# Token attention of a two-block model: the causal term moved from the matrix engine to VectorE, diagonal blocks first, weights used two steps later

## The chip, the cores and the metric

The kernel runs on one core of a Trainium2 chip. The time is device microseconds of one execution; the number that is compared is the median over runs of the same program. The engines are named as the profile names them: PE is TensorE (PEld its weight loads), DVE is VectorE, ACT is ScalarE, POOL is GpSimd, SP is SyncE, which issues the transfers.

## The reference, cut to what matters

Two model blocks run one after the other on 1024 tokens of width 1024. The change lies in the second block, in the causal attention over tokens of its first layer (12 heads, 64 + 32 query and key features, 64 value features):

```python
def one_block(args):
    q_blk, blk = args
    sc = jnp.einsum('bqhd,bkhd->bhqk', q_blk, k, preferred_element_type=jnp.float32) * scale
    q_pos = blk * Q_BLOCK + jnp.arange(Q_BLOCK)
    mask = k_pos[None, :] <= q_pos[:, None]
    sc = jnp.where(mask[None, None], sc, -jnp.inf)
    p = jax.nn.softmax(sc, axis=-1).astype(v.dtype)
    return jnp.einsum('bhqk,bkhd->bqhd', p, v)
```

The last 32 features of a query are turned by its position first (`t1 * cos - t2 * sin`, `t1 * sin + t2 * cos`).

## The kernel before, in words

The whole program is one straight run of stages. The token attention is one of them, from about 2409 to 2820 us of the profiled span. It is written by `attention` (line 2957), which is called once with `causal` true for the 12 token heads and twice, with other arguments, for an attention over 256 memory rows; only the causal call is touched by the change.

**Work of one head `u`.** (1) `project` (L3655, its products at L285): the head's keys, values and queries come out of 30 products of rounded operands, into two pairs of PSUM banks. ACT copies them out (`take`: L3686 to L3691; L3687 writes the rounded queries), and DVE turns the last 32 query features: two products of a PSUM operand with the table `rot` (L3270, L3271), their sum (L3272, both operands in SBUF) into the exact queries, and a copy of that sum into the rounded queries `q_rounded` (L3273). ACT rounds the next slot of weights (L268) and POOL makes the remainder of that slot (L277, both operands in SBUF). (2) `turn_values` (L3680): the values are turned by 16 small products. (3) `maxima` (L3129, L3132): rounded scores of 128 queries against all keys up to their diagonal, plus a rounded causal term, for each of 8 query blocks; DVE takes their maxima (L3241). They need the rounded queries and keys. (4) `to_rows` (L3144), a negation on DVE (L3285) and two transfers bring the maxima into the 97th row of the exact queries. (5) Exact scores (L3178) are keys of one block of 128 against 512 queries or what is left of them above the diagonal; on a diagonal block a second product, identity times a causal mask in float32 (L3182), adds the causal term in the same bank. ACT takes the exponential (L3223) into one of four buffers `pr`. (6) `weigh` (L3112) multiplies values by these weights into bank 6 or 7, where the left out half of the rows collects the sum of weights. (7) DVE divides (`normalise`: L3254, L3255). POOL multiplies finished pairs of heads by a gate (L3702) and makes a remainder (L3724, both operands in SBUF) in every second head.

**Order.** All of it is an order written out by hand, `seq`: for each head S(u), the steps (5) and (6), then R(u+1), which is (4), then P(u+2), which is (1). Inside S(u) stand (2) and (3) for head u+1. The queues of each engine are in order and wait on counts. S(u) has 12 steps, one per block of scores: four for the first 512 queries (key blocks 0 to 3, all on the diagonal, 512, 384, 256 and 128 columns wide), eight for the second 512 (key blocks 0 to 3, full, then 4 to 7 on the diagonal). On PE a step `n` is: wait until the exponential of step n-2 has left its bank (banks 4 and 5 alternate), scores, on the diagonal the mask product, in step 1 `turn_values(u+1)`, then `weigh(n-1)`, then in steps 2 to 9 one of the 8 `maxima(u+1, b)`. After step 11 come `to_rows(u+1)` and `weigh` of the last step. The first maxima wait for ACT and DVE to have taken out the queries of head u+1 (`evacuated`, L3124 to L3127).

On DVE the order was, for each head: the four instructions of the turn in P, right behind the projection; in S two maxima of the next head, `normalise(u, 0)`, six maxima; then the negation in R, then `normalise(u, 1)`.

Of the kernel before, what the change touches and what calls it, by code (L numbers as in the profile page):

```python
# [24 lines left out]
ALU = mybir.AluOpType  # L25
AX = mybir.AxisListType

P = 128
# [126 lines left out]
def build(nc, a):  # L155
    ctx = ExitStack()
    with ctx:
# [40 lines left out]
        def sem_again(name):  # L198

            return spare.pop(0) if spare else sem(name)  # L200
# [2756 lines left out]
        def attention(iters, U, dq, keys_n, scale, q_of, k_of, v_of, out_of, sfx, rounded, project=None, gating=None):  # L2957
# [43 lines left out]
            if causal:  # L3001
                steps = [(u, t, s) for u in range(U) for t in range(2) for s in range(4 * t + 4)]
                last = lambda t: 4 * t + 3
            else:
                steps = [(u, t, s) for u in range(U) for t in range(2) for s in range(keys_n // P)]
                last = lambda t: keys_n // P - 1
            step_at = {st: n for n, st in enumerate(steps)}
            span = lambda t, s: (max(HALF * t, P * s) if causal else HALF * t, HALF * (t + 1))
            base, b_s, b_o, b_p, b_do = pe_done.n, pe_s.n, pe_o.n, act_p.n, dve_o.n
# [9 lines left out]
            with ExitStack() as scope:  # L3019
# [4 lines left out]
                if causal:  # L3024

                    neg = sb_in(scope, "att_neg" + sfx, [CH, 2, P])
                    row_out = nc.dram_tensor("att_rows", (2, CH * P), F32, kind="Internal").ap()
                    row_s, row_in = sem_again("att_rows_written"), sem_again("att_rows_loaded")

                def looped(eng, body):  # L3030
# [6 lines left out]
                with nc.Block() as block:  # L3037
# [41 lines left out]
                    def _(pe):  # L3079
                        def body(i):  # L3080
                            reached = {"act": -1, "dve": -1}

                            def reads_of(e, value):

                                if value > reached[e]:
                                    reached[e] = value
                                    pe.wait_ge(free[e].sem, val(i, after[e][-1], value))
# [15 lines left out]
                            def weigh(n):  # L3103
                                u, t, s = steps[n]
                                lo, hi = span(t, s)
                                g = 2 * u + t

                                pe.wait_ge(act_p.sem, val(i, len(steps), b_p + n + 1))
                                if s == 0 and (g >= 2 or i is not None):

                                    pe.wait_ge(dve_o.sem, val(i, 2 * U, b_do + g - 1))
                                nc.tensor.matmul(ps[:, 6 + t, lo - HALF * t:HALF], v_of(u, s), pr[:, n % 4, 0:hi - lo],  # L3112
                                                 start=(s == 0), stop=(s == last(t))).then_inc(pe_o.sem, 1)

# [32 lines left out]
                            for kind, u in seq:  # L3147
# [17 lines left out]
                                if kind == "S":  # L3165
# [33 lines left out]
                    def _(act):  # L3199
# [5 lines left out]
                        def body(i):  # L3205
                            for kind, u in seq:
# [7 lines left out]
                                if kind == "S":  # L3214
                                    for n, (u2, t, s) in enumerate(steps):
                                        if u2 != u:
                                            continue
                                        lo, hi = span(t, s)
                                        act.wait_ge(pe_s.sem, val(i, len(steps), b_s + n + 1))
                                        if n >= 4 or i is not None:  # L3220
# [4 lines left out]
                                        if causal and u + 1 < U and n == step_at[(u, 0, 1)]:  # L3225
                                            take_part(i, "V", u + 1)
                                        if causal and u % 2 == 0 and n == step_at[(u, 1, 4)]:
                                            gating.high(act, u // 2)
# [5 lines left out]
                    def _(dve):  # L3234
# [25 lines left out]
                        def body(i):  # L3260
                            late = None
                            if i is not None:
                                link.loop(i, dve_links)
                            for kind, u in seq:
                                if kind == "P":

                                    j = at[("Q", u, 0)]
                                    dve.wait_ge(pe_done.sem, val(i, J, base + j + 1))
                                    q_ = q_of(u)[64:96]
                                    nc.vector.tensor_tensor(q_, pair[j % 2][64:96], rot[64:96], ALU.mult)  # L3270
                                    link(nc.vector.tensor_tensor(t_b[64:96], pair[j % 2][96:128], rot[96:128], ALU.mult))  # L3271
                                    link(nc.vector.tensor_tensor(q_, q_, t_b[64:96], ALU.add))  # L3272
                                    nc.vector.tensor_copy(rounded(u)[0][64:96], q_).then_inc(dve_free.sem, 1)  # L3273

                                    dve.wait_ge(dve_free.sem, val(i, after["dve"][-1], b_e["dve"] + after["dve"][j]))
                                if kind == "A":
# [13 lines left out]
                                if kind == "S":  # L3290
                                    between = range(2) if causal and u + 1 < U else ()
                                    for b in between:
                                        take_maxima(i, u + 1, b)
# [20 lines left out]
            if causal:  # L3314
                stream["slot"] += U * iters
                over([(row_s, 16 * U), (row_in, 16 * U)])

# [829 lines left out]
```

## Time and profile before

| what | us |
|---|---|
| median of 3 runs | 3370.74 (3360.85 to 3375.93) |
| profiled execution, its own time | 3378.57 |
| span of that execution in the profile | 3376.4 |
| PE busy in the span | 3083.4 (91%) |
| DVE busy | 1305.8 (39%) |
| ACT busy | 974.6 (29%) |
| POOL busy | 808.8 (24%) |
| mean granted clock of TensorE | 0.941 of 2.4 GHz |

The profiled execution is 7.83 us above the median of the runs, and its span is 2.17 us short of its own time. Busy time is what an engine spent inside instructions; a matrix instruction's end is modelled and runs somewhat past the start of the next. "Idle before" is the time that an engine stood still ahead of an instruction, with the one that released it.

### The profile page before, as it was taken

Reading aid. Unit: us, or ns where it says so; the run is one execution under the profiler, and the core shown is the slowest. Engines: PE = TensorE matmul, PEld = TensorE weight load, DVE = VectorE, ACT = ScalarE, POOL = GpSimd, SP = SyncE. Lnnn points to the kernel's source line nnn. Section 1 sums busy time; section 2 is a strip of 40 time slices with the busy share of each in tenths; the row PEclk is TensorE's granted clock in tenths of the full one; section 3 lists DMA queues with packets and bytes.
Section 4 is the critical chain, followed back from the end, with each engine's and each line's share of the span. In section 5 each row is a group of like instructions: output and inputs, shape, how many; then the busy total and the mean of one; then the engine's idle time right before and its main releaser. Section 6 shows DMA issues by size and latency. Waiting matters only on the chain. (4 is left out here: it accounts for less than half of the span.)

```text
span 3376.4 us, 33623 instructions
## 1 busy us (share of the span) xinstructions
PE 3083.4 (91%) x14024; PEld 2306.9 (68%) x14024; DVE 1305.8 (39%) x1342; ACT 974.6 (29%) x1262; POOL 808.8 (24%) x380
## 2 busy tenths in 40 slices
PE   8899999999989798899999999898699999888896
PEld 3677777877766476688888787676466666666555
DVE  5153111333426443300000245321656663539455
ACT  3232222212133123311111344231234341336212
POOL 1223111215332122312121345331021111223100
PEclk9999999999989898899999999998799999899898
DMA  9311111252132342111111233312100001120201
GB/s 353 135 51 63 50 50 56 106 174 76 63 138 80 109 167 71 48 50 47 46 45 48 75 125 112 103 56 78 56 20 13 19 20 69 56 75 32 91 13 50
DMA packets 76486, 261.01 MB, mean 77 GB/s; under 512 B 8049, under 2 KB 12385, under 8 KB 75329
## 3 DMA queue, kind: packets, MB, share of 16 engines
q1 hardware_dynamic: 76352, 259.13, 21.8%
q8 instruction: 97, 1.59, 0.2%
q14 instruction: 37, 0.30, 0.0%
HBM read 207.10 MB, written 51.99 MB: 77 GB/s over the span
## 5 line engine op out<-in xcount | busy, mean ns | idle before, releaser
L277 POOL TENSOR_TENSOR w_lo_sb<-raw_w_sb,w_hi_sb 128x1024 fp32r<-128x1024 f32 x231 | 577.9, 2503 | 2061.6 <-ACT w_hi_sb L268 2061.5
L268 ACT ACTIVATE w_hi_sb<-raw_w_sb 128x1024 fp32r<-128x1024 f32 x231 | 243.1, 1052 | 437.7 <-PE ps L285 401.6
L285 PE MATMUL ps<-merged_parts_hi_sb,w_hi_sb 128*128 128x512 f32 x832 | 335.3, 403 | 23.0 <-PEq L500 12.5
L285 PE MATMUL ps<-merged_parts_lo_sb,w_hi_sb 128*128 128x512 f32 x832 | 330.6, 397 | 0.0
L285 PE MATMUL ps<-h_hi_sb,w_hi_sb 128*128 128x512 f32 x720 | 295.7, 411 | 17.7 <-PEq L872 10.7
L285 PE MATMUL ps<-h_lo_sb,w_hi_sb 128*128 128x512 f32 x720 | 288.8, 401 | 0.0
L285 PE MATMUL ps<-merged_parts_hi_sb,w_lo_sb 128*128 128x512 f32 x832 | 275.3, 400 | 0.0
L285 PE MATMUL ps<-h_hi_sb,w_lo_sb 128*128 128x512 f32 x720 | 245.4, 401 | 0.0
L285 PE MATMUL ps<-z_lo,w_hi_sb 128*128 128x512 f32 x512 | 207.3, 405 | 0.0
L285 PEld LDWEIGHTS ps<-merged_parts_hi_sb,w_hi_sb 128*128 128x128 f32 x832 | 158.2, 190 | 67.3 <-issue 19.0
L2732 DVE TENSOR_TENSOR ffn_hidden_sb<-ffn_hidden_sb,ps 128x1024 f32 x20 | 24.4, 1221 | 431.6 <-PE ps L285 431.6
L285 PEld LDWEIGHTS ps<-merged_parts_hi_sb,w_lo_sb 128*128 128x128 f32 x832 | 158.3, 190 | 39.3
L285 PEld LDWEIGHTS ps<-merged_parts_lo_sb,w_hi_sb 128*128 128x128 f32 x832 | 158.4, 190 | 38.8 <-issue 0.5
L285 PE MATMUL ps<-z_hi,w_hi_sb 128*128 128x512 f32 x384 | 162.5, 423 | 19.1 <-PEq L872 5.6
L285 PEld LDWEIGHTS ps<-h_hi_sb,w_hi_sb 128*128 128x128 f32 x720 | 137.9, 192 | 56.2 <-issue 21.5
L285 PEld LDWEIGHTS ps<-h_hi_sb,w_lo_sb 128*128 128x128 f32 x720 | 137.9, 192 | 33.6
L285 PEld LDWEIGHTS ps<-h_lo_sb,w_hi_sb 128*128 128x128 f32 x720 | 138.1, 192 | 32.5 <-issue 1.0
L285 PE MATMUL ps<-hid_hi_sb,w_hi_sb 128*128 128x512 f32 x352 | 141.5, 402 | 7.6 <-DVE hid_lo_sb L2827 7.6
L285 PE MATMUL ps<-hid_hi_sb,w_lo_sb 128*128 128x512 f32 x352 | 140.3, 398 | 0.0
L285 PE MATMUL ps<-hid_lo_sb,w_hi_sb 128*128 128x512 f32 x352 | 139.3, 396 | 0.0
L285 PE MATMUL ps<-z_hi,w_lo_sb 128*128 128x512 f32 x384 | 135.2, 406 | 0.0
L3178 PE MATMUL ps<-qh_sb,kh_sb 97*128 97x512 f32 (+3 forms) x288 | 122.8, 508 | 13.1 <-DMA qh_sb<-att_rows 10.4
(571 smaller groups left out, 5579.2 us busy)
## 6 DMA issues: line engine op xcount, KB each, us to landing
raw_w_sb<-in_w SPq DMA_DIRECT2D x231, 512.0 KB, 3.2
ada_w_sb<-in_ada SPq DMA_DIRECT2D x48, 512.0 KB, 6.7
inbox_sb<-gates_out SPq DMA_DIRECT2D x24, 512.0 KB, 4.1
gates_out<-outbox_sb SPq DMA_DIRECT2D x16, 512.0 KB, 2.6
inbox_sb<-sums_out SPq DMA_DIRECT2D x16, 512.0 KB, 4.7
spilled_sum<-x_sb SPq DMA_DIRECT2D x32, 256.0 KB, 2.0
x_sb<-spilled_sum SPq DMA_DIRECT2D x2, 4096.0 KB, 13.7
x_sb<-in_x SPq DMA_DIRECT2D x4, 1024.0 KB, 11.7
```

What stands on the lines that cost most here:

```text
L268: nc.scalar.activation(w_hi[:, n % RING].rearrange("p t m -> p (t m)"), raw_w[:, n % RAW], ACT.Copy).then_inc(w_rounded.sem, 1)
L277: nc.gpsimd.tensor_tensor(w_lo[:, n % RING].rearrange("p t m -> p (t m)"), raw_w[:, n % RAW], flat_hi, ALU.subtract).then_inc(w_split.sem, 1)
L285: mm = nc.tensor.matmul(o, wt, xs, start=start and part == 0 and xs is x_hi, stop=stop and part == 1)
L2732: return nc.vector.tensor_tensor(late[:, tile], late[:, tile], src, ALU.mult)
L3178: mm = nc.tensor.matmul(ps[:, 4 + n % 2, 0:hi - lo], k_of(u)[0:dq + 1, s * P:(s + 1) * P], q_of(u)[0:dq + 1, lo:hi], start=True, stop=not ...
```

## The change

In the causal call alone: the mask product of PE on diagonal blocks goes. In its place DVE adds the mask (`causal_term`) to the first 128 columns of the scores in their PSUM bank and counts `causal_s`, on which ACT's exponential of that step now waits. So that the eight diagonal blocks are steps 0 to 7, the blocks of the second half are taken in the order 4, 5, 6, 7, 0, 1, 2, 3; the last step is now a full one. `weigh` is issued two steps behind its scores instead of one, and behind the step's maxima instead of ahead of them. On DVE the turn of the queries (`turn_queries`) leaves P, for all heads from the third on, and stands in S of the head before, behind the second causal term; its last instruction is no longer a copy of the sum, but the sum is formed twice, first into the rounded queries. Maxima are taken one behind each causal term from the third on, and `normalise(u, 0)` comes behind six of them, not two.

```diff
-                steps = [(u, t, s) for u in range(U) for t in range(2) for s in range(4 * t + 4)]
-                last = lambda t: 4 * t + 3
+                blocks = ((0, 1, 2, 3), (4, 5, 6, 7, 0, 1, 2, 3))
+                steps = [(u, t, s) for u in range(U) for t in range(2) for s in blocks[t]]
+                begins = lambda t: 4 * t
+                last = lambda t: 3
...
+                            behind = 2 if causal else 1
...
-                                        diag = causal and s >= 4 * t
-                                        mm = nc.tensor.matmul(ps[:, 4 + n % 2, 0:hi - lo],
-                                                              k_of(u)[0:dq + 1, s * P:(s + 1) * P],
-                                                              q_of(u)[0:dq + 1, lo:hi], start=True, stop=not diag)
-                                        if diag:
-                                            mm = nc.tensor.matmul(ps[:, 4 + n % 2, 0:P], ident, C("mask_kq"),
-                                                                  start=False, stop=True)
-                                        mm.then_inc(pe_s.sem, 1)
+                                        nc.tensor.matmul(ps[:, 4 + n % 2, 0:hi - lo],
+                                                         k_of(u)[0:dq + 1, s * P:(s + 1) * P],
+                                                         q_of(u)[0:dq + 1, lo:hi], start=True, stop=True
+                                                         ).then_inc(pe_s.sem, 1)
                                         if causal and u + 1 < U and n - mine[0] == 1:
                                             turn_values(u + 1)
-                                        if n > mine[0]:
-                                            weigh(n - 1)
                                         if causal and u + 1 < U:
                                             if 2 <= n - mine[0] < 2 + CH:
                                                 maxima(u + 1, n - mine[0] - 2)
+                                        if n - mine[0] >= behind:
+                                            weigh(n - behind)
+                                    if causal:
+                                        weigh(mine[-2])
                                     if causal and u + 1 < U:
                                         to_rows(u + 1)
                                     weigh(mine[-1])
...
-                                        act.wait_ge(pe_s.sem, val(i, len(steps), b_s + n + 1))
+                                        if on_diagonal[n]:
+                                            act.wait_ge(*causal_s.at(diagonals[n]))
+                                        else:
+                                            act.wait_ge(pe_s.sem, val(i, len(steps), b_s + n + 1))
...
+                            def turn_queries(u):
+                                j = at[("Q", u, 0)]
+                                dve.wait_ge(pe_done.sem, base + j + 1)
+                                q_ = q_of(u)[64:96]
+                                nc.vector.tensor_tensor(q_, pair[j % 2][64:96], rot[64:96], ALU.mult)
+                                link(nc.vector.tensor_tensor(t_b[64:96], pair[j % 2][96:128], rot[96:128], ALU.mult))
+                                link(nc.vector.tensor_tensor(rounded(u)[0][64:96], q_, t_b[64:96], ALU.add))
+                                nc.vector.tensor_tensor(q_, q_, t_b[64:96], ALU.add).then_inc(dve_free.sem, 1)
+                                dve.wait_ge(dve_free.sem, b_e["dve"] + after["dve"][j])
+
+                            def causal_term(n):
+                                dve.wait_ge(pe_s.sem, b_s + n + 1)
+                                nc.vector.tensor_tensor(ps[:, 4 + n % 2, 0:P], ps[:, 4 + n % 2, 0:P], C("mask_kq"), ALU.add
+                                                        ).then_inc(causal_s.sem, 1)
...
+                                if kind == "P" and u < 2:
+                                    turn_queries(u)
...
+                                    if causal:
+                                        for j in range(CH):
+                                            causal_term(step_at[(u, 0, 0)] + j)
+                                            if 1 < u + 1 < U and j == 1:
+                                                turn_queries(u + 1)
+                                            if u + 1 < U and j >= 2:
+                                                take_maxima(i, u + 1, j - 2)
                                     normalise(i, u, 0)
-                                    if between:
-                                        for b in range(2, CH):
+                                    if causal and u + 1 < U:
+                                        for b in range(CH - 2, CH):
                                             take_maxima(i, u + 1, b)
```

## Rows read from the trace of the kernel before

**Rows 1.** Section 1 of the page: busy time, share of the span, instructions.

```profile
PE 3083.4 (91%) x14024; PEld 2306.9 (68%) x14024; DVE 1305.8 (39%) x1342; ACT 974.6 (29%) x1262; POOL 808.8 (24%) x380
```

**Rows 2.** Table by stretch, one head: us, busy PE, PEld, DVE, ACT, POOL, PEclk.

```profile
2580.00:2611.75 31.75, 30.57 (x134) 20.56 (x133) 20.72 (x17) 13.01 (x20) 3.05 (x1) 1.00 0.05 18
```

**Rows 3.** Timeline of TensorE in one head (start, duration, idle before and its releaser).

```profile
2579.99 1.02 PE L3178 MATMUL ps<-qh_sb,kh_sb 97*128 97x512 f32 x2
...
2582.03 2.00 PE L3680 MATMUL ps<-cst_sb,vt_sb 64*128 64x64 f32 x16
...
2583.96 1.13 PE L3112 MATMUL ps<-att_p_t_sb,vh_sb 128*128 128x512 f32 x2
...
2584.92 0.60 PE L3178 MATMUL ps<-qh_sb,kh_sb 97*128 97x256 f32 x2
...
2585.36 0.38 PE L3182 MATMUL ps<-cst_sb 128*128 128x128 f32 x2
...
2585.58 0.81 PE L3112 MATMUL ps<-att_p_t_sb,vh_sb 128*128 128x384 f32 x2
...
2586.88 0.30 PE L3129 MATMUL ps<-k_rounded_sb,q_rounded_sb 96*128 96x128 f32 x1 [0.49 <-DVE q_rounded_sb L3273]
...
2594.30 0.56 PE L3129 MATMUL ps<-k_rounded_sb,q_rounded_sb 96*128 96x512 f32 x2 [0.69 <-DVE att_max_t_sb L3241]
...
2611.73 0.59 PE L3178 MATMUL ps<-qh_sb,kh_sb 97*128 97x512 f32 x1
```

**Rows 4.** Timeline of VectorE in the same head.

```profile
2580.26 1.22 DVE L3270 TENSOR_TENSOR qh_sb<-ps,rot_sb 32x1024 f32<-32x1024 f32 x1 [2.98 <-PE ps L285]
...
2584.01 2.72 DVE L3273 CAST q_rounded_sb<-qh_sb 32x1024 fp32r<-32x1024 f32 x1
```

**Rows 5.** Timeline of ScalarE in the same head.

```profile
2582.96 0.95 ACT L3223 ACTIVATE att_p_t_sb<-ps 128x512 f32<-128x512 f32 x2
```

**Rows 6.** Timeline of GpSimd over the token attention.

```profile
2554.41 2.79 POOL L3724 TENSOR_TENSOR z_lo<-z_sb,z_hi 128x1024 fp32r<-128x1024 f32 x1
...
2583.14 3.05 POOL L277 TENSOR_TENSOR w_lo_sb<-raw_w_sb,w_hi_sb 128x1024 fp32r<-128x1024 f32 x1 [3.38 <-ACT w_hi_sb L268]
```

**Rows 7.** VectorE groups by shape in the token attention (busy us, mean ns).

```profile
L3241 DVE TENSOR_REDUCE att_max_t_sb<-ps 128x1 f32<-128x128 f32 x12 | 3.5, 292 | 20.0 <-PE ps L3132 20.0
...
L3661 DVE CAST k_rounded_sb<-kh_sb 32x1024 fp32r<-32x1024 f32 x1 | 0.7, 684 | 0.0
```

**Rows 8.** Timelines of VectorE and GpSimd around 2211 and 3013 us.

```profile
2211.12 1.23 DVE L3571 TENSOR_TENSOR rope_ang_sb<-ps,rot_sb 32x1024 f32<-32x1024 f32 x1
...
2212.38 2.13 DVE L3572 TENSOR_TENSOR kh_sb<-kh_sb,rope_ang_sb 32x1024 f32<-32x1024 f32 x1
...
2211.02 2.41 POOL L277 TENSOR_TENSOR w_lo_sb<-raw_w_sb,w_hi_sb 128x1024 fp32r<-128x1024 f32 x1 [7.75 <-ACT w_hi_sb L268]
...
3013.46 5.95 DVE L3875 SCALAR_TENSOR_TENSOR lru_xc_sb<-lru_raw_sb,vec_sb,lru_xc_sb 128x1024 f32<-128x1024 f32 x3
...
3013.53 3.47 POOL L277 TENSOR_TENSOR w_lo_sb<-raw_w_sb,w_hi_sb 128x1024 fp32r<-128x1024 f32 x1 [15.95 <-ACT w_hi_sb L268]
```

**Rows 9.** Timeline of TensorE: three idle stretches that ended.

```profile
2158.56 0.80 PE L285 MATMUL ps<-h_hi,w_hi_sb 128*128 128x512 f32 x1 [2.64 <-POOL h_lo L2907]
...
2798.02 0.67 PE L3178 MATMUL ps<-qh_sb,kh_sb 97*128 97x512 f32 x1 [2.62 <-issue]
...
2821.48 0.77 PE L285 MATMUL ps<-z_hi,w_hi_sb 128*128 128x512 f32 x1 [5.62 <-PEq L872]
```

**Rows 10.** Table by stretch (columns of rows 2): the time behind those three.

```profile
2158.60:2162.00 3.40, 3.40 (x8) 2.73 (x9) 0.00 (x0) 0.00 (x0) 1.14 (x1) 0.50 0.07 25
...
2798.00:2805.00 7.00, 6.98 (x28) 4.48 (x29) 1.95 (x3) 2.34 (x5) 0.00 (x0) 1.00 0.01 2
...
2821.50:2827.50 6.00, 6.00 (x14) 4.80 (x15) 2.28 (x2) 1.06 (x1) 0.00 (x0) 0.50 1.06 411
```

More of the change, by code:

```diff
@@ L3001, in attention @@
             if causal:
-                steps = [(u, t, s) for u in range(U) for t in range(2) for s in range(4 * t + 4)]
-                last = lambda t: 4 * t + 3
+                blocks = ((0, 1, 2, 3), (4, 5, 6, 7, 0, 1, 2, 3))
+                steps = [(u, t, s) for u in range(U) for t in range(2) for s in blocks[t]]
+                begins = lambda t: 4 * t
+                last = lambda t: 3
             else:
                 steps = [(u, t, s) for u in range(U) for t in range(2) for s in range(keys_n // P)]
+                begins = lambda t: 0
                 last = lambda t: keys_n // P - 1
             step_at = {st: n for n, st in enumerate(steps)}
+            on_diagonal = [causal and s >= 4 * t for _, t, s in steps]
+            diagonals = [sum(on_diagonal[:n + 1]) for n in range(len(steps))]
             span = lambda t, s: (max(HALF * t, P * s) if causal else HALF * t, HALF * (t + 1))
@@ L3028, in attention @@
                     row_s, row_in = sem_again("att_rows_written"), sem_again("att_rows_loaded")
+                    causal_s = sem_again("att_scores_causal")
                 def looped(eng, body):
@@ L3108, in weigh @@
                                 pe.wait_ge(act_p.sem, val(i, len(steps), b_p + n + 1))
-                                if s == 0 and (g >= 2 or i is not None):
+                                if s == begins(t) and (g >= 2 or i is not None):
                                     pe.wait_ge(dve_o.sem, val(i, 2 * U, b_do + g - 1))
                                 nc.tensor.matmul(ps[:, 6 + t, lo - HALF * t:HALF], v_of(u, s), pr[:, n % 4, 0:hi - lo],
-                                                 start=(s == 0), stop=(s == last(t))).then_inc(pe_o.sem, 1)
+                                                 start=(s == begins(t)), stop=(s == last(t))).then_inc(pe_o.sem, 1)
                             def turn_values(u):
@@ L3226, in body @@
                                             take_part(i, "V", u + 1)
-                                        if causal and u % 2 == 0 and n == step_at[(u, 1, 4)]:
+                                        if causal and u % 2 == 0 and n == step_at[(u, 1, 0)]:
                                             gating.high(act, u // 2)
@@ L3263, in body @@
                                 link.loop(i, dve_links)
-                            for kind, u in seq:
[L3265 to L3275, printed above, removed]
+                            def turn_queries(u):
[11 more added lines that the diff above has]
+                                                        ).then_inc(causal_s.sem, 1)
+                            for kind, u in seq:
+                                if kind == "P" and u < 2:
+                                    turn_queries(u)
                                 if kind == "A":
@@ L3290, in body @@
                                 if kind == "S":
-                                    between = range(2) if causal and u + 1 < U else ()
-                                    for b in between:
-                                        take_maxima(i, u + 1, b)
+                                    if causal:
[5 more added lines that the diff above has]
+                                                take_maxima(i, u + 1, j - 2)
                                     normalise(i, u, 0)
-                                    if between:
-                                        for b in range(2, CH):
+                                    if causal and u + 1 < U:
+                                        for b in range(CH - 2, CH):
                                             take_maxima(i, u + 1, b)
@@ L3315, in attention @@
                 stream["slot"] += U * iters
-                over([(row_s, 16 * U), (row_in, 16 * U)])
+                over([(row_s, 16 * U), (row_in, 16 * U), (causal_s, diagonals[-1])])
         def memory_branch(layer, qm, Z, pairs=None, behind=(), pairs_scope=None):
```

## The prediction

> **What bounds the kernel now.** I read the page first, then the stretch of the token attention in the table by stretch, then one head of it engine by engine. The page: PE is busy 91% of the span, DVE 39% [rows 1]. One head takes 31.75 us, from the first score product of one to that of the next (2579.99 to 2611.73) [rows 3], and PE is busy for 30.57 of it at a granted clock of 1.00, the upper level, 2.4 GHz [rows 2]. So ten of the twelve heads are PE work end to end, and a microsecond saved or lost on PE is one of the kernel's time. PE stands still twice in a head: 0.49 us ahead of the first maxima, until DVE has the rounded queries, and 0.69 us ahead of the fifth, until DVE has read an earlier one [rows 3]. All times below count from the head's first score product.
>
> **What is removed.** A mask product takes 0.22 us (2585.36 to 2585.58) [rows 3]; eight per head are 1.76 us. The second idle stretch goes too: six maxima now stand ahead of the division that held them up, so 0.69 us more. On DVE the copy at the end of the queries' turn goes, 2.72 us [rows 4].
>
> **What is added on DVE.** No row shows a sum in PSUM of a PSUM operand and a mask. The nearest is a reduction of the same 128 x 128 tile, 0.29 us [rows 7]; below it cannot be much, above it I allow 0.4. I take 0.29. Eight per head are 2.3 us on an engine that is busy 20.72 of 31.75 [rows 2]; they cost the path only where something waits. Behind the causal term is the exponential, but with the weights used two steps later a full step of PE work covers that chain (0.27 us from PE to DVE as at 2580.26 [rows 4], 0.29, then 0.6 for the exponential, against a score and a weigh of 0.9 us each). I cost it at nothing; without that cover it would be some 0.3 us in each of four narrow steps.
>
> **What is moved, and this decides.** The turn of the next head's queries began at 0.27, right behind the projection (2580.26) [rows 4]. Now it stands behind the second causal term. The first two scores without their masks end at 2.04 - 2 x 0.22 = 1.60 (2579.99 to 2582.03) [rows 3]; 0.27 later the causal term, 0.29, and the turn starts at 2.18. Its instructions are 1.25 us apart (2580.26 to 2584.01 for three) [rows 4]. The two products end at 4.68 and the first sum could end at 5.90, the second at 7.15.
>
> But both sums have both operands in SBUF, and POOL is then in its remainder (L277), from 3.15 on (2583.14) [rows 6]. The same three operations stand once more in the trace, beside that same POOL instruction: the product with a PSUM operand took 1.23 us, the sum with two SBUF operands 2.13, ending 1.08 us after POOL's end at 2213.43 [rows 8]. So the first sum ends 1.08 after POOL. Alone POOL takes 2.41 [rows 8] and ends at 5.56; first sum 6.64, second sum 7.89. In five of the ten heads POOL has a further remainder (L3724) queued directly behind, as at 2554.41 [rows 6]. Three DVE operations in a row with two SBUF operands, beside one of POOL, took 5.95 us, and POOL's 3.47 [rows 8]: POOL got in behind the first of them, and the second waited for it. So in these heads L3724 gets in between the two sums: second sum at 6.64 + 2.41 + 1.08 = 10.13.
>
> The Trainium skill, SBUF — State Buffer, section Who interferes with whom, says that a VectorE instruction with two SBUF inputs contends with a GpSimd instruction that reads SBUF, and that the second to issue is blocked until the first ends; the trace agrees (2.13 against 1.23). Against the new last instruction speaks VectorE: DVE Perf Modes, section The perf-mode tier table: a float32 copy in SBUF runs in a double-rate mode, a sum of two tensors does not. The trace agrees where nothing else runs, 0.68 us for the copy of that shape [rows 7]; by that alone the swap would cost 0.54 us a head, while the copy that goes took 2.72 in its place.
>
> The first maxima follow DVE by 0.15 (2586.73 to 2586.88) [rows 3, 4]: at 8.04, in five heads at 10.28. Before, they ran at 6.89, and PE had by then also done the weigh products of the first two steps (0.96, from 2583.96 to 2584.92 [rows 3], and three quarters of it, 0.72) and three masks. Now both weigh products stand behind the maxima. The balance of a head is 8.04 - 6.89 = 1.15 later, plus 1.68 still to do, minus five masks (1.10), minus 0.69: **+1.04 us**; in the other five heads 2.24 more, **+3.28**. Ten heads: +21.6 us. Were nothing blocked, 7.30 in place of 8.04 gives +0.30 a head.
>
> **The clock.** The third score waits for the first exponential, which ACT starts at 2.97 (2582.96) [rows 5]; it ends near 4.2, and PE is then idle for 3.8 or 6.1 us, ten times. After idle stretches of 5.62 and 2.64 us [rows 9] the granted clock fell to 0.50, the level of 1.2 GHz, for 6.0 and 3.4 us of work [rows 10], which loses half of that, 3.0 and 1.7 us; after one of 2.62 us it stayed at 1.00 [rows 9, 10]. So each stretch costs from nothing to 3.0 us. I take 1.7 for the shorter (nearest to 2.64) and 3.0 for the longer: 5 x 1.7 + 5 x 3.0 = +23.5 us.
>
> **Start, first and last head.** In the first two turns the sum ends 1.08 after POOL where the copy ended 0.54 after it (2586.73 against 2583.14 + 3.05) [rows 4, 6]: +1.1. The first head's S has no turn in it: -1.76 - 0.69. The last has no maxima, and its third score waits some 0.6 for the causal term and the exponential: -1.16. Together -2.5. SP's and POOL's queues are not moved; the transfers of the maxima's row get a full weigh product and the projection as cover, as before.
>
> **Sum.** 21.6 + 23.5 - 2.5 = +42.6 us. The profiled execution took 3378.57 us, 7.83 above the median; the sum is a difference within it, and I set it on the median: 3370.74 + 42.6 = 3413 us.
>
> **The rivals.** (a) *Only one of the two costs comes*: the sums pass beside POOL, but the clock falls (10 x 0.30 + 17 - 2.5 = +17.5, 3388), or the sums wait but the clock holds (+19, 3390). For it: the stretch of 2.62 us that left the clock alone; against it: all the waits here are longer. (b) *Neither*: +0.5, 3371. (c) *Faster*: the rounded queries are there when PE gets to the first maxima, so that masks and both idle stretches go: 10 x (1.76 + 0.49 + 0.69) + 2.5 = -32, 3339 us. It is decided by one point: whether DVE ends the turn before about 4.0 us. For it, the turn is 1.5 us shorter (four times 1.25 against 6.47); against it, it starts 1.9 later, and PE gets to the maxima without two weigh products. (d) *The reordering does nothing, as the exponentials were covered before*: only the masks count, that is (b) with less; it is in (b).
>
> **How the numbers follow.** Forecast 0.61 (3395 to 3424), (a) 0.17, (b) and (d) 0.08, (c) 0.08; 0.06 for what I do not see. About 0.5%, 17 us, is what a measurement here can tell from no change. Slower by more than that, above 3388: the forecast, most of (a) and half of the unseen, 0.78. Within: the rest of (a) and (b), 0.14. Faster: (c), 0.08. The range leaves out (b), (c) and half of the unseen: 3374 to 3424; its lower end takes in (a) and a bit of run to run scatter (the three runs span 15 us), its upper end 1.1 us more per head.
>
> **What would show it.** In the profile after: a head of about 35 to 37 us, by turns shorter and longer; PE idle ahead of the first maxima for 3.8 and 6.1 us, released by DVE's second sum; DVE's sums at over 2 us each while POOL is busy; a granted clock of 0.50 behind these stretches; no products at the mask's line; the causal term near 0.29 us. Wrong it is if the idle stretch ahead of the first maxima is under 1 us, or if the clock stays at 1.00 through the heads.

## The result and the profile after

The changed kernel takes 3405.93 us (median of 4 runs, 3404.91 to 3411.37); the kernel before, run beside it, 3373.34 (4 runs, 3360.85 to 3377.93). The ratio is 1.0109, 95% interval 1.0092 to 1.0127: about 1.1% slower. Predicted were 3413 us, a range of 3374 to 3424, and slower with 0.78.

The predicted sum, +42.6 us, was one for the stage. I take the stage from the first product of the first head's projection to the first product of the output projection behind the last head. The table by stretch gives it for the kernel before (us, then busy time of PE, PEld, DVE, ACT and POOL, granted clock, share of the transfers, GB/s):

```profile
2409.49:2821.48 411.99, 375.81 (x1584) 252.74 (x1585) 248.99 (x205) 151.66 (x235) 71.97 (x26) 0.96 0.06 23
```

and for the changed kernel, with a short head, a long head, the low clock in each, then the start of the first head and of the last:

```profile
2401.20:2855.89 454.69, 384.03 (x1393) 248.28 (x1393) 281.34 (x301) 150.59 (x235) 69.05 (x26) 0.86 0.06 21
2586.29:2620.86 34.57, 30.89 (x117) 20.07 (x116) 22.37 (x25) 12.91 (x20) 2.35 (x1) 0.90 0.04 16
2620.86:2657.91 37.05, 31.34 (x117) 20.21 (x116) 24.40 (x25) 11.96 (x19) 8.03 (x3) 0.86 0.04 15
2592.00:2598.80 6.80, 4.54 (x11) 2.92 (x12) 3.40 (x6) 0.66 (x2) 0.00 (x0) 0.51 0.20 77
2626.00:2636.20 10.20, 5.34 (x13) 3.21 (x13) 6.00 (x6) 0.66 (x2) 3.64 (x2) 0.51 0.15 51
...
2444.10:2456.10 12.00, 11.97 (x33) 8.12 (x34) 1.91 (x6) 2.35 (x5) 0.72 (x1) 0.52 0.00 0
2831.00:2837.80 6.80, 6.75 (x11) 3.41 (x12) 3.23 (x6) 1.47 (x3) 0.00 (x0) 0.51 0.00 0
```

The stage went from 411.99 to 454.69 us, +42.7. Heads alternate between 34.6 and 37.05 us, against 31.75 [rows 3], and the granted clock of the stage fell from 0.96 to 0.86. PE issues 192 products fewer in the program (14024 before [rows 1], 13832 after), and its busy time in the stage rose all the same, by 8.2 us: at 0.51, the lower level of 1.2 GHz, two weigh products of 512 columns take 2.02 us (L3122 at 2594.72), against 1.02 at the upper level (2609.06). The medians moved by less, +32.6 us, because the rest of the program, which the change doesn't touch, is not equally long from one execution to the next: span less stage is 2964.4 us in the profiled execution before, 2950.2 after, and 2941.2 to 2958.5 in the eight runs below. The kernel before alone ran between 3354.13 and 3377.93 us in 20 runs; against the medians of the 16 that stood beside the experiments (3367.31 and 3361.96) the changed kernel's 3405.93 lies 38.6 and 44.0 us higher, though it was not run beside those. So I compare stages and heads below, and times only where several runs stand behind them.

The page's first section of the changed kernel (busy time, share, instructions; [rows 1] before):

```profile
PE 3076.6 (90%) x13832; PEld 2292.3 (67%) x13832; DVE 1338.5 (39%) x1438; ACT 973.7 (29%) x1262; POOL 806.1 (24%) x380
```

The groups that the change made or moved (busy us, mean ns, idle before and its releaser):

```profile
L3284 DVE TENSOR_TENSOR qh_sb<-qh_sb,att_tb_t_sb 32x1024 f32<-32x1024 f32 x12 | 28.8, 2400 | 0.4
L3289 DVE TENSOR_TENSOR ps<-ps,cst_sb 128x128 f32<-128x128 f32 x96 | 28.7, 299 | 113.7 <-PE ps L3187 113.2
...
L3283 DVE TENSOR_TENSOR q_rounded_sb<-qh_sb,att_tb_t_sb 32x1024 fp32r<-32x1024 f32 x12 | 22.8, 1904 | 0.4
...
L3139 PE MATMUL ps<-k_rounded_sb,q_rounded_sb 96*128 96x512 f32 (+2 forms) x144 | 69.8, 541 | 52.2 <-DVE qh_sb L3284 52.1
```

The causal term (L3289) takes 0.299 us. The first maxima (L3139) waited 52.1 us in all for the second sum (L3284): once 5.25 us in front of the first head, five times 3.67 and five times 5.70. The wait for VectorE's reading of the maxima, 0.69 us a head [rows 3], is gone.

The timeline of the changed kernel: the waits of a short head and of a long one (DVE, POOL, PE, compare [rows 3, 4, 6]), and the start of the last head:

```profile
2590.82 2.04 DVE L3283 TENSOR_TENSOR q_rounded_sb<-qh_sb,att_tb_t_sb 32x1024 fp32r<-32x1024 f32 x1
2592.90 1.22 DVE L3284 TENSOR_TENSOR qh_sb<-qh_sb,att_tb_t_sb 32x1024 f32<-32x1024 f32 x1
...
2589.44 2.35 POOL L277 TENSOR_TENSOR w_lo_sb<-raw_w_sb,w_hi_sb 128x1024 fp32r<-128x1024 f32 x1 [3.38 <-ACT w_hi_sb L268]
...
2594.26 0.45 PE L3139 MATMUL ps<-k_rounded_sb,q_rounded_sb 96*128 96x128 f32 x1 [3.67 <-DVE qh_sb L3284]
...
2625.40 2.04 DVE L3283 TENSOR_TENSOR q_rounded_sb<-qh_sb,att_tb_t_sb 32x1024 fp32r<-32x1024 f32 x1
2627.47 3.25 DVE L3284 TENSOR_TENSOR qh_sb<-qh_sb,att_tb_t_sb 32x1024 f32<-32x1024 f32 x1
...
2624.01 2.35 POOL L277 TENSOR_TENSOR w_lo_sb<-raw_w_sb,w_hi_sb 128x1024 fp32r<-128x1024 f32 x1 [32.22 <-ACT w_hi_sb L268]
2626.31 3.33 POOL L3747 TENSOR_TENSOR z_lo<-z_sb,z_hi 128x1024 fp32r<-128x1024 f32 x1
...
2630.86 0.45 PE L3139 MATMUL ps<-k_rounded_sb,q_rounded_sb 96*128 96x128 f32 x1 [5.70 <-DVE qh_sb L3284]
...
2829.04 3.36 DVE L3265 RECIPROCAL att_rec_t_sb<-ps 64x512 f32<-64x512 f32 x1 [0.78 <-PE ps L3122]
...
2831.05 4.33 PE L3187 MATMUL ps<-qh_sb,kh_sb 97*128 97x512 f32 x6 [2.04 <-issue]
2832.43 0.68 DVE L3266 TENSOR_TENSOR z_sb<-ps,att_rec_t_sb 64x512 f32<-64x512 f32 x1
2833.18 0.30 DVE L3289 TENSOR_TENSOR ps<-ps,cst_sb 128x128 f32<-128x128 f32 x1
```

Short head, started at 2586.29: the first sum ends at 2592.86, 1.07 us after POOL's L277 (2591.79); the second takes a plain 1.22; the first maxima come 7.97 us into the head. Long head, started at 2620.86: the first sum ends 1.08 after L277 (2626.36), the second 1.08 after L3747 (2629.64), and the maxima come at 10.00. L3747 is queued directly behind L277 and gets in between the two sums.

### The profile page after: what moved, and what is told of

It reads as the page before. It is cut to its first block and busy times, and to the rows that moved or that the text cites. A ratio compares the mean times of both kernels' runs of the same rounds, so it can differ in the third digit from the quotient of the medians.

```text
span 3404.9 us, 33335 instructions
## 1 busy us (share of the span) xinstructions
PE 3076.6 (90%) x13832; PEld 2292.3 (67%) x13832; DVE 1338.5 (39%) x1438; ACT 973.7 (29%) x1262; POOL 806.1 (24%) x380
## 5 line engine op out<-in xcount | busy, mean ns | idle before, releaser
L277 POOL TENSOR_TENSOR w_lo_sb<-raw_w_sb,w_hi_sb 128x1024 fp32r<-128x1024 f32 x231 | 570.8, 2472 | 2067.1 <-ACT w_hi_sb L268 2066.9
L285 PEld LDWEIGHTS ps<-h_lo_sb,w_hi_sb 128*128 128x128 f32 x720 | 137.7, 191 | 32.2 <-issue 1.0
L3122 PE MATMUL ps<-att_p_t_sb,vh_sb 128*128 128x512 f32 (+3 forms) x288 | 139.2, 575 | 0.0
L3187 PE MATMUL ps<-qh_sb,kh_sb 97*128 97x512 f32 (+3 forms) x288 | 126.8, 532 | 12.7 <-DMA qh_sb<-att_rows 10.5
```

What stands on the lines that cost most here:

```text
L277: nc.gpsimd.tensor_tensor(w_lo[:, n % RING].rearrange("p t m -> p (t m)"), raw_w[:, n % RAW], flat_hi, ALU.subtract).then_inc(w_split.sem, 1)
L285: mm = nc.tensor.matmul(o, wt, xs, start=start and part == 0 and xs is x_hi, stop=stop and part == 1)
L3187: nc.tensor.matmul(ps[:, 4 + n % 2, 0:hi - lo], k_of(u)[0:dq + 1, s * P:(s + 1) * P], q_of(u)[0:dq + 1, lo:hi], start=True, stop=True).the ...
```

## The experiments

| run | stage, us | granted clock | heads, us | ahead of the first maxima, us | time, us (runs) |
|---|---|---|---|---|---|
| before | 411.99 | 0.96 | 31.75 | 0.49 | see the text |
| after | 454.69 | 0.86 | 34.6 / 37.05 | 3.67 / 5.70 | 3405.93 (4) |
| x1 | 435.87 | 0.88 | 34.1 | 2.88 | 3396.17 (1) |
| x2 | 430.00 | 0.94 | 32.2 / 34.2 | 0.58 / 0.90 | 3373.27 (1) |
| x3 | 412.01 | 0.93 | 31.43 | 0.65 | 3365.34 (1) |
| x4 | 392.11 | 0.93 | 29.37 | 0.61 | 3341.80 (5) |
| x5 | 440.17 | 0.90 | 31.4 to 34.3 / 35.2 to 36.4 | 2.81 / 4.84 | 3391.98 (1) |
| x6 | 457.03 | 0.85 | 34.6 / 37.07 | 3.67 / 5.70 | 3409.54 (1) |
| x7 | 434.08 | 0.88 | 34.1 | none; 2.70 ahead of the third score | 3389.48 (1) |
| x8 | 391.94 | 0.94 | 29.37 | 0.60 | 3340.38 (5) |

The kernel before took 3367.31 us beside x1 to x4 (8 runs) and 3361.96 beside x5 to x8 (8 runs). Heads are the second to the tenth. Two heads of x2, three of x3 and four each of x4 and x8 are 0.5 to 1.4 us longer than the table says: in these the clock fell once for 3.4 us.

### Do the sums wait for GpSimd? (x1)

The second product of the turn goes into the PSUM bank that it reads, so each sum has one operand in PSUM; nothing is moved.

```diff
-nc.vector.tensor_tensor(q_, pair[j % 2][64:96], rot[64:96], ALU.mult)
-link(nc.vector.tensor_tensor(t_b[64:96], pair[j % 2][96:128], rot[96:128], ALU.mult))
-link(nc.vector.tensor_tensor(rounded(u)[0][64:96], q_, t_b[64:96], ALU.add))
-nc.vector.tensor_tensor(q_, q_, t_b[64:96], ALU.add).then_inc(dve_free.sem, 1)
+link(nc.vector.tensor_tensor(q_, pair[j % 2][64:96], rot[64:96], ALU.mult))
+t_ = pair[j % 2][64:96]
+link(nc.vector.tensor_tensor(t_, pair[j % 2][96:128], rot[96:128], ALU.mult))
+link(nc.vector.tensor_tensor(rounded(u)[0][64:96], q_, t_, ALU.add))
+nc.vector.tensor_tensor(q_, q_, t_, ALU.add).then_inc(dve_free.sem, 1)
```

> The changed kernel, but the second product of the query turn is written back into its PSUM bank, so that neither sum has two operands in SBUF; nothing else differs. Theory (both sums wait for POOL): the sums take 1.2 us each in every head, PE is idle ahead of the first maxima for about 3.1 us in all ten heads instead of 3.67 and 5.70, the heads become alike at about 33.7 us (34.57 and 37.06 in the changed kernel), and the stage, from the first projection product to the first product behind it, falls from 454.7 to about 433 us. Rival (POOL plays no part, the turn is late by its place alone): idle stretches and heads stay as in the changed kernel, stage 455.

The timeline of x1 in one head:

```profile
2584.91 1.22 DVE L3283 TENSOR_TENSOR q_rounded_sb<-qh_sb,ps 32x1024 fp32r<-32x1024 f32 x1
2586.16 1.22 DVE L3284 TENSOR_TENSOR qh_sb<-qh_sb,ps 32x1024 f32<-32x1024 f32 x1
...
2583.49 2.35 POOL L277 TENSOR_TENSOR w_lo_sb<-raw_w_sb,w_hi_sb 128x1024 fp32r<-128x1024 f32 x1 [3.38 <-ACT w_hi_sb L268]
...
2587.53 0.45 PE L3139 MATMUL ps<-k_rounded_sb,q_rounded_sb 96*128 96x128 f32 x1 [2.88 <-DVE qh_sb L3284]
```

The first sum now starts while L277 runs (to 2585.84) and takes 1.22 us; so does the second. The wait is 2.88 us in all ten heads, and short and long heads are no more: 0.79 and 2.82 us of waiting were contention. (Expected were a wait of 3.1 us and a stage of 433.) GpSimd gains too: its L3747 takes 2367 ns on average here, 3188 in the changed kernel. What stays, 2.88 us and the low clock behind it, is the place of the turn.

### What does the low clock cost? (x2)

In each of these waits TensorE runs products whose results nobody reads, into a bank that is free then; the outputs don't depend on them.

```diff
+if causal and 1 < u + 1 < U and n - mine[0] == 2:
+    evacuated("act", ("V", u + 1, 0))
+    for _ in range(5 if u % 2 else 3):
+        nc.tensor.matmul(pair[at[("V", u + 1, 0)] % 2][:, 0:HALF], ident, C("sel"), start=True, stop=True)
 if causal and u + 1 < U:
     if 2 <= n - mine[0] < 2 + CH:
         maxima(u + 1, n - mine[0] - 2)
```

> The changed kernel with three or five extra products of 512 columns (identity times a constant, into a bank that the second maxima overwrite) in the idle stretch ahead of the first maxima of each of the ten heads. Theory (the clock takes its own share): the granted clock stays at 1.00 through the heads, the heads fall to about 32.8 and 35.0 us, the stage from 454.7 to about 436 us, though PE does more work. Rival (the wait alone is the cost, the clock's share is small): heads within 0.5 us of 34.57 and 37.06, or longer by the extra products.

A short and a long head of x2 by stretch, columns as above:

```profile
2569.57:2601.78 32.21, 31.46 (x124) 19.73 (x122) 22.27 (x25) 12.89 (x20) 2.35 (x1) 1.00 0.05 17
2601.78:2636.00 34.22, 33.15 (x128) 20.48 (x126) 24.30 (x25) 11.95 (x19) 8.03 (x3) 1.00 0.05 16
```

The sums are as late as they were, but the granted clock is 1.00, and the heads are 2.35 and 2.83 us shorter, the stage 24.7: that is the clock's share, predicted at 23.5. The expectation of this run had put it at some 19 us (a stage of 436).

### Both costs at once (x3)

Both edits, with two of the extra products in place of three or five.

```diff
-    for _ in range(5 if u % 2 else 3):
+    for _ in range(2):
```

> Both at once: sums with one operand in PSUM, and two extra products in the idle stretch. Theory (late place, contention and clock add up): only the late place is left, which is worked out at +0.3 us a head: heads of about 32.0 us, stage about 417 us (412.0 in the kernel before, 454.7 in the changed one). Rival (a further cost that is not on the list, such as the causal term on VectorE): heads over 33 us at a clock of 1.00.

A head of x3 by stretch:

```profile
2570.04:2601.47 31.43, 30.61 (x121) 19.35 (x120) 21.47 (x25) 12.90 (x20) 2.35 (x1) 1.00 0.05 18
```

With neither cost the head is 31.43 us, 0.3 shorter than before, and the stage, 412.01, is that of the kernel before. So the two costs are the whole loss of the stage; what the change saves in a head, the masks' 1.76 us and the two old waits (0.49 and 0.69), goes into the 2.9 us that the turn comes too late. Expected were heads of 32.0 us and a stage of 417. Three heads and the ends still had a low clock: the ten heads together are 1.6 us shorter than before, start, first and last head 1.6 us longer.

### The turn split, weights ahead of maxima (x4)

The two products of the turn go back behind the projection, where the kernel before had them; the sums stay behind the second causal term, with an operand in PSUM; and `weigh` stands ahead of the maxima.

```diff
+def turn_products(u):
+    j = at[("Q", u, 0)]
+    dve.wait_ge(pe_done.sem, base + j + 1)
+    link(nc.vector.tensor_tensor(q_of(u)[64:96], pair[j % 2][64:96], rot[64:96], ALU.mult))
+    link(nc.vector.tensor_tensor(pair[j % 2][64:96], pair[j % 2][96:128], rot[96:128], ALU.mult))
...
+if kind == "P":
+    turn_products(u)
...
-if causal and u + 1 < U:
-    if 2 <= n - mine[0] < 2 + CH:
-        maxima(u + 1, n - mine[0] - 2)
 if n - mine[0] >= behind:
     weigh(n - behind)
+if causal and u + 1 < U:
+    if 2 <= n - mine[0] < 2 + CH:
+        maxima(u + 1, n - mine[0] - 2)
```

> The changed kernel with the two products of the turn back behind the projection, only the sums behind the second causal term and with one operand in PSUM, and in each step the weigh product ahead of the maxima. Theory (what was lost is the late turn, and the masks off PE are worth 1.76 us a head): PE idle ahead of the first maxima under 1.2 us, clock 1.00, heads about 29.7 us, stage about 389 us, time about 3350 us, 0.7% under the kernel before. Rival (the causal term on VectorE costs what the masks cost on PE): heads of 31 us or more, time within 0.3% of the kernel before.

One head of x4 by stretch:

```profile
2622.45:2651.82 29.37, 28.57 (x117) 18.68 (x116) 21.32 (x25) 13.03 (x20) 2.36 (x1) 1.00 0.06 19
```

and the timeline of its start:

```profile
2623.98 1.24 DVE L3280 TENSOR_TENSOR ps<-ps,rot_sb 32x1024 f32<-32x1024 f32 x1
2625.26 0.50 DVE L3291 TENSOR_TENSOR ps<-ps,cst_sb 128x128 f32<-128x128 f32 x2
2625.78 1.22 DVE L3285 TENSOR_TENSOR q_rounded_sb<-qh_sb,ps 32x1024 fp32r<-32x1024 f32 x1
2627.04 1.22 DVE L3286 TENSOR_TENSOR qh_sb<-qh_sb,ps 32x1024 f32<-32x1024 f32 x1
...
2628.41 0.30 PE L3139 MATMUL ps<-k_rounded_sb,q_rounded_sb 96*128 96x128 f32 x1 [0.61 <-DVE qh_sb L3286]
```

The sums end at 5.81 us of the head, and the first maxima wait 0.61. The head is 29.37 us, 2.4 below the kernel before, which the masks (1.76) and the second wait (0.69) account for. Four of the nine heads are 0.8 to 1.3 us longer, as the clock fell there; expected were a clock of 1.00 and a stage of 389 us, and it is 392.1. What the new order alone would give with the masks left on PE was not run. The time is 3341.80 us, 0.9934 of before (0.9909 to 0.9959): the offload pays once its wait is out of the way.

### Order alone (x5) and the price of the causal term (x6)

x5 is the changed kernel with nothing but the last part of x4's diff, `weigh` ahead of the maxima. x6 adds every causal term twice:

```diff
+link(nc.vector.tensor_tensor(ps[:, 4 + n % 2, 0:P], ps[:, 4 + n % 2, 0:P], C("mask_kq"), ALU.add))
 nc.vector.tensor_tensor(ps[:, 4 + n % 2, 0:P], ps[:, 4 + n % 2, 0:P], C("mask_kq"), ALU.add
                         ).then_inc(causal_s.sem, 1)
```

> The changed kernel with one edit of order on TensorE: in each step of a head the weighting product stands ahead of the next head's maxima. Theory: the first maxima wait for the end of the turn of queries on VectorE, whose place in time this edit does not move; one weighting product of 512 columns (some 0.85 us) now runs inside the wait, so the waits of 3.67 and 5.70 us become about 2.8 and 4.85 us, the heads 33.6 and 36.1 us or a little less if the low clock is shorter, and the stage 454.7 - 10 x 0.9, about 445 to 446 us. Rival: what TensorE waits for moves with its own order (a bank that comes free late, an earlier product); then the waits stay at 3.7 and 5.7 us and the stage at 453 to 456 us.

> The changed kernel with each of its 96 causal terms added twice, by two dependent instructions of about 0.30 us. Theory: the causal terms lie beside TensorE's work at every place but ahead of the turn of queries, and there GpSimd's hold on the sums, not VectorE's own queue, sets the end: both sums end about 1.1 us behind GpSimd's instruction as they do now. So the waits ahead of the first maxima stay within 0.3 us of 3.67 and 5.70 us, the heads within 0.4 us of 34.5 and 37.05 us, the stage 455 to 459 us (454.7 now). Rival 1: the two terms ahead of the turn shift it by their length; the waits grow by 2 x 0.35 = 0.7 us, the stage by 7 to 8 us (462). Rival 2: every causal term is on the path of its block; 96 x 0.35 = 34 us more, 488 us.

x5: the waits are 2.81 and 4.84 us, as expected, one weighting product shorter; the stage is shorter than expected (440.2, not 445), since the clock now fell for 3.4 or 6.8 us in a head, in one not at all, in place of 6.8 and 10.2. x6 in the timeline, a short head and the sums of a long one:

```profile
2595.01 1.71 DVE L3283 TENSOR_TENSOR q_rounded_sb<-qh_sb,att_tb_t_sb 32x1024 fp32r<-32x1024 f32 x1
...
2598.12 0.45 PE L3139 MATMUL ps<-k_rounded_sb,q_rounded_sb 96*128 96x128 f32 x1 [3.67 <-DVE qh_sb L3284]
...
2631.34 3.24 DVE L3284 TENSOR_TENSOR qh_sb<-qh_sb,att_tb_t_sb 32x1024 f32<-32x1024 f32 x1
...
2630.18 3.32 POOL L3749 TENSOR_TENSOR z_lo<-z_sb,z_hi 128x1024 fp32r<-128x1024 f32 x1
```

VectorE runs 96 instructions of 0.30 us more, the stage is 2.3 us longer (1.3 of it ahead of the first score, where no causal term stands), and the waits are to the hundredth what they were. The first sum starts 0.34 us later in the head than in the changed kernel (4.87 against 4.53) and is 0.33 shorter (1.71 against 2.04): its end is set by GpSimd. The second ends 1.08 after L3749. So in the changed kernel the causal term is off the path, and GpSimd, not VectorE's queue, sets the end of the sums.

### The whole turn early (x7)

x1 with the whole turn back behind the projection, ahead of the first causal term:

```diff
-if kind == "P" and u < 2:
+if kind == "P":
     turn_queries(u)
...
-if 1 < u + 1 < U and j == 1:
-    turn_queries(u + 1)
```

> The kernel of the run x1 (sums with one operand in PSUM) with the whole turn of queries put back behind the projection, ahead of the first causal term, as the kernel before had it; masks and weights as in the changed kernel. Theory: VectorE's four operations end some 5 us behind the last projection product, so the first maxima no longer wait, but the first causal term comes after them, at about 5.3 us in place of 1; its exponential follows and the third score block can start only at about 6.2 us, while TensorE has the first two score blocks and the turn of values ahead of it, 3.4 us. The wait of some 2.5 to 2.9 us then stands ahead of the third score block in place of the first maxima (2.89 us in x1), the heads are 33.7 to 34.4 us and the stage 433 to 440 us (435.9 in x1). Rival: the place of the turn behind the second causal term is what costs; with the turn early the waits are gone, the heads are 30 to 31 us and the stage 398 to 408 us.

The timeline of x7:

```profile
2581.32 0.50 DVE L3289 TENSOR_TENSOR ps<-ps,cst_sb 128x128 f32<-128x128 f32 x2
...
2582.31 1.22 PE L3187 MATMUL ps<-qh_sb,kh_sb 97*128 97x256 f32 x2 [2.70 <-ACT att_p_t_sb L3234]
```

The wait only changed its place: the first causal term comes 5.3 us into the head (it started at 2576.01), and the third score waits 2.70 us for its exponential. Neither place in VectorE's queue is right for the whole turn; x4's split, together with the weights ahead of the maxima, takes the wait away.

### The last head (x8)

x4, with the last head's first two causal terms taken ahead of the multiplication that ends the normalising of the head before.

```diff
...
+if u == U - 1 and j == 1:
+    normalise(i, u - 1, 1, first=False)
...
-    normalise(i, late, 1)
+    normalise(i, late, 1, then=not (causal and kind == "R" and u == U - 1))
```

> The kernel of the run x4 with one edit in the last head: the multiplication that ends the normalising of the head before it (0.68 us, VectorE) comes behind the last head's first two causal terms, not ahead of the first. Theory: in the last head the first causal term stands in VectorE's queue behind that reciprocal and multiplication, and the third score block waits for its exponential; 0.68 to 0.7 us of that wait of 1.42 us go, and if the low clock behind it goes too (6.8 us at half) another 3.4 us: the stage 391.4 us, or 388.0 us with the clock, against 392.1 in x4, and the time 0.7 to 4 us under x4's. Rival: the third score block waits for something else in the last head; the 1.42 us stay and the stage is 392 us.

The last head's start in the timeline of x4, whose multiplication is L3266:

```profile
2767.97 0.68 DVE L3266 TENSOR_TENSOR z_sb<-ps,att_rec_t_sb 64x512 f32<-64x512 f32 x1
2768.69 0.50 DVE L3291 TENSOR_TENSOR ps<-ps,cst_sb 128x128 f32<-128x128 f32 x2
...
2769.68 1.22 PE L3187 MATMUL ps<-qh_sb,kh_sb 97*128 97x256 f32 x2 [1.42 <-ACT att_p_t_sb L3234]
```

and in that of x8:

```profile
2765.76 1.22 PE L3187 MATMUL ps<-qh_sb,kh_sb 97*128 97x256 f32 x2 [0.62 <-ACT att_p_t_sb L3234]
```

The time behind the third score by stretch, x4:

```profile
2769.20:2776.00 6.80, 6.32 (x12) 3.58 (x13) 0.72 (x3) 1.47 (x4) 0.00 (x0) 0.53 0.00 0
```

and x8:

```profile
2765.90:2769.30 3.40, 3.40 (x8) 2.05 (x9) 0.61 (x3) 0.58 (x2) 0.00 (x0) 0.54 0.00 0
2769.30:2776.00 6.70, 6.70 (x24) 4.04 (x23) 3.52 (x6) 2.62 (x6) 0.00 (x0) 1.00 0.00 0
```

The wait falls from 1.42 to 0.62 us, the low clock that goes with it from 6.8 us to 3.4 (one profiled execution of each), and the last head from 25.93 to 23.85. The stage shows only 0.2 of these 2.1 us: the time up to the first score came out 1.1 us longer than in x4, the first head 0.4 and the heads behind it 0.5, none of which the edit touches. So the stage, 391.9, doesn't decide between the expectation (391.4 or 388.0) and its rival (392); the wait does. The time, 3340.38 us, is not told apart from x4's; against before it is 0.9928 (0.9903 to 0.9953). Both are faster than both kernels that were compared.

## Why the prediction was right

**The mechanism: right.** The first maxima wait for the second sum, and the sums wait for GpSimd: predicted idle 3.8 and 6.1 us, measured 3.67 and 5.70. The first maxima were set at 8.04 and 10.28 us of the head; they came at 7.97 and 10.00. The price of the contention was 0.74 and 2.98 us (8.04 and 10.28 against 7.30); x1 shows 0.79 and 2.82. The cited rule of the Trainium skill (SBUF — State Buffer, Who interferes with whom) agrees: two SBUF operands 2.04 us, one of them in PSUM 1.22, beside the same GpSimd instruction. x6 shows the release from the other side: the sum's end doesn't move when its start does.

**The clock: right in sum.** 1.7 and 3.0 us were predicted, 23.5 for ten heads. By the rows of after, 4.54 and 5.34 us of work at 0.51 lose half, 2.2 and 2.6 us, 24 for ten; x2 gives 24.7 for the stage. The spread between short and long was taken too wide.

**The causal term: right.** 0.299 us against an estimate of 0.29, and nothing on the path (x6).

**The balance of a head: too high.** +1.04 and +3.28 were added up from the differences of single ends. PE's own account of after is simpler: masks -1.76, the two old waits -0.49 and -0.69, the new wait +3.67 or +5.70, which is +0.73 and +2.76, 4.1 us less for ten heads; with the clock a head is 34.7 and 37.1 us, measured 34.57 and 37.05. Part of it is the long wait: GpSimd's second remainder didn't begin behind the first sum, as I had it, but at once behind L277 (2626.31), and so the long head's second sum ended, and its first maxima came, 0.28 us earlier than forecast; in the short head that is 0.07. The rest, 0.24 us a head in both, lies in the balance of products, which I had added up from the spacing of single ones; the runs don't show which of them it is.

**Start, first and last head: wrong.** Predicted -2.5 us, measured +2.9: +0.57 up to the first score (2444.12 - 2401.20 against 2451.84 - 2409.49), +0.92 in the first head (33.84 against 32.92), +1.38 in the last (24.84 against 23.46). Up to the first score I had counted two turns at 0.54 us each, but only the first is waited for, 5.25 us against 4.72 in the kernel before:

```profile
2425.69 0.45 PE L3129 MATMUL ps<-k_rounded_sb,q_rounded_sb 96*128 96x128 f32 x1 [4.72 <-DVE q_rounded_sb L3273]
```

The step that failed is that I left the clock out of the two heads. In the first head it stays at 0.52 for 12.0 us of work behind the first score; before, by its table by stretch,

```profile
2451.80:2455.20 3.40, 3.36 (x6) 1.94 (x7) 0.00 (x0) 0.60 (x1) 0.28 (x1) 0.50 0.00 0
```

for 3.4 us: half of 12.0 less half of 3.4 is 4.3 us, more than the 2.45 that the masks and the wait give back. By that it would be +1.8, and it is +0.92; the rest is open. In the last head 6.8 us at 0.51 cost 3.4 us (half of 6.75). The 0.6 us that I had put ahead of the third score don't come (the six score products from 2831.05 on show no idle stretch among them), so the gain is the masks' 1.76, and the sum is +1.6 against +1.38. VectorE's queue, in which the first causal term stands behind the reciprocal (3.36 us) and the multiplication (0.68), isn't shown to have lowered the clock here, since it falls as the head begins, behind the idle stretch of 2.04 us. In x4, where the third score does wait, it is that queue, as x8 shows. I had looked for what the new wait queues behind in the middle heads, where a projection lies between the two, but not at the end.

**The sum: right, by two errors.** The ten heads rose by 39.8 us (313.3 to 353.1) where 45.1 stood, the ends by 2.9 where -2.5 stood; together 42.7 against 42.6. The terms are good to some 5 us, and that the sum is good to 0.1 is luck.

**The rivals.** (a), only one of the two costs, is x1 and x2: 435.9 and 430.0 us of stage, +23.9 and +18.0 against +17.5 and +19 in the prediction (x1's heads are 2.7 us longer than x3's, where the clock held, and 1.7 stood for that); (b), neither, is x3 at +0.0 against +0.5. (c), which needed the turn to end before about 4.0 us, does not come with this order; x4 gets most of what it promised (-19.9 us of stage, -32 predicted) with the sums ending at 5.81, because PE then has a weigh product, ahead of the maxima, to do meanwhile (in x5 that alone took 0.86 us off each wait).

## What to carry to other kernels

When work is moved to an engine with room, look at what it delays in that engine's queue: here the added instruction cost nothing, and the four that it pushed back cost everything, in a place that x7 shows can't be repaired by moving them all the other way. Here a sum of VectorE with both operands in SBUF that met a GpSimd instruction ended 1.07 to 1.08 us behind it, so an operand left in PSUM was worth 18.8 us of the stage (x1). A wait of a few microseconds on TensorE is to be priced with the low clock behind it (2.35 and 2.83 us a head in x2), at both ends of a stage too.

## What the runs showed of the hardware that I had not expected

- How long an idle stretch is doesn't alone tell whether the clock falls. Ahead of the last head 2.62 us left it at 1.00 in the kernel before [rows 9, 10]; 2.04 us in the changed kernel were followed by 6.8 us at 0.51, and 2.05 with 0.62 shortly behind, in x8, by 3.4 us. In x5 the same wait of 2.81 us, five times, was followed once by no fall, three times by one of 3.4 us and once by one of 6.8.
- The clock also fell where TensorE had hardly stood still. In three of x4's four longer heads the longest idle stretch of the 20 us ahead was 0.19 to 0.20 us (0.54 in the fourth), and TensorE then ran at 0.50 for 3.4 us. One of the three, in the timeline and by stretch:

```profile
2536.31 0.97 PE L3187 MATMUL ps<-qh_sb,kh_sb 97*128 97x256 f32 x2 [0.19 <-ACT att_p_t_sb L3234]
...
2533.20:2536.60 3.40, 3.21 (x20) 2.34 (x19) 3.30 (x5) 3.33 (x6) 0.93 (x1) 1.00 0.00 0
2536.60:2540.00 3.40, 3.40 (x9) 2.16 (x9) 2.41 (x5) 0.91 (x3) 3.40 (x2) 0.50 0.23 69
```

  Why is open; not every fall of the clock can be priced from a wait.
- The first head of the attention ran 12.0 us of unbroken work at 0.52 in the changed kernel and 3.4 in the kernel before, after idle stretches of 10.52 and 10.45 us. The eight other kernels with the change show it too: 10.5 to 12.0 us at 0.50, after 9.85 to 10.60 us of idle time. So it comes with the change, in every profiled execution of it; why is open.
- VectorE's second sum begins 0.03 us after the first has ended (2627.44 to 2627.47), and still GpSimd's next instruction, begun before that end (2626.31), got in between: the second sum ended 1.08 us behind it. Both paid: the sum took 3.25 us in place of 1.22, and GpSimd's instruction 3.33 where x1's takes 2.37.
- Before, the copy that the change removes took 2.72 us beside GpSimd [rows 4, 6], and a copy of that shape with nothing in its way 0.68 [rows 7]; the sum in its place took 1.22 alone and 2.04 to 3.25 beside GpSimd. Here what either cost was decided more by what GpSimd did then than by which of the two it was.
